# GpSimd adds the squares of the tokens, and the first key multiplications of two heads are interleaved by token tile

### Which function is being tuned?

```python
def rmsnorm(x, g):
    xf = x.astype(jnp.float32)
    y = xf * lax.rsqrt(jnp.mean(xf * xf, axis=-1, keepdims=True) + NORM_EPS)
    return (y * g.astype(jnp.float32)).astype(x.dtype)
...
    for layer in range(DEPTH):
        u = rmsnorm(h, norm_mix_g[layer])          # h: (1, 1040, 1024)
        proj = u @ w_in[layer]
        qa, ka, va, qr, kr, vr, gr_out, g_a, g_r = jnp.split(proj, SPLIT_POINTS, axis=-1)
...     # differential attention, retention, gates, h = h + merged @ w_out
        u = rmsnorm(h, norm_mlp_g[layer])
        h = h + jnp.square(jax.nn.relu(u @ w_up[layer])) @ w_down[layer]
    out = rmsnorm(h, final_norm_g)
    return out[:, N_META:]
```

### What was edited?

GpSimd adds the seven squared tiles, in a program of its own that waits for each square and for its own last sum; VectorE has no such additions left. And in the first quarter of the keys TensorE takes feature tile 0 for head 0, then for head 1, then tile 1 for head 0, then for head 1; before, it took tiles 0 and 1 for head 0 and then both for head 1.

```diff
--- before.py
+++ after.py
@@ -356,7 +356,7 @@
 
     "w_hi": "ScalarE rounded a tile", "w_lo": "VectorE worked out a tile's rest",
     "xt_hi": "ScalarE rounded transposed tokens", "sq_act": "ScalarE squared a tile of them",
-    "sq_sum": "VectorE added a tile's squares to tile 0's",
+    "sq_sum": "GpSimd added a tile's squares to tile 0's",
     "xq_in": "the own tokens are in", "own_sq": "ScalarE summed their squares",
     "xt_lo": "VectorE worked out their rest", "xo_gain": "VectorE put the gain on the own tokens",
     "xo_hi": "ScalarE rounded them", "xo_lo": "their rest is there",
@@ -745,13 +745,17 @@
                     pe.wait_ge(S["kf"], h)
                     pe.wait_ge(S["qT_lo"], 2)
                     pe.wait_ge(S["p_out"], 9)
-                w_h, w_l = weights(("K", h))
-                for k in (2 * q, 2 * q + 1):
+                if h < 2 and q == 0:
+                    pairs = ((0, 0), (1, 0), (0, 1)) if h == 0 else ((1, 1),)
+                else:
+                    pairs = ((h, 2 * q), (h, 2 * q + 1))
+                for head, k in pairs:
+                    w_h, w_l = weights(("K", head))
                     pe.wait_ge(S["xt_lo"], k + 1)
                     cols = slice(k * P, (k + 1) * P)
                     for n in range(3):
                         part = slice(n * PART, (n + 1) * PART)
-                        mm = passes(psum[:, KEY_BANKS[h == 1][n], 0:PART], w_h[:, cols], w_l[:, cols],
+                        mm = passes(psum[:, KEY_BANKS[head == 1][n], 0:PART], w_h[:, cols], w_l[:, cols],
                                     xt_hi[k][:, part], xt_lo[k][:, part], k == 0, k == KT - 1)
                 return mm
 
@@ -1310,6 +1314,15 @@
                     ended(*step)
                     run(step)
 
+        @block.gpsimd
+        def _(pool):
+            for k in range(1, KT):
+                pool.wait_ge(S["sq_act"], k + 1)
+                if k > 1:
+                    pool.wait_ge(S["sq_sum"], k - 1)
+                nc.gpsimd.tensor_tensor(xt_raw[:, 0, :], xt_raw[:, 0, :], xt_raw[:, k, :], ALU.add)\
+                    .then_inc(S["sq_sum"], 1)
+
         @block.vector
         def _(dve):
             links = [0]
@@ -1353,13 +1366,6 @@
                 dve.wait_ge(S[f"xt_in{k}"], 16)
                 dve.wait_ge(S["xt_hi"], k + 1)
                 low_of(xt_lo[k][:, :], xt_raw[:, k, :], g_mix[:, k:k + 1], xt_hi[k][:, :]).then_inc(S["xt_lo"], 1)
-
-            def add_squares(k):
-                dve.wait_ge(S["sq_act"], k + 1)
-                if k > 1:
-                    dve.wait_ge(S["sq_sum"], k - 1)
-                nc.vector.tensor_tensor(xt_raw[:, 0, :], xt_raw[:, 0, :], xt_raw[:, k, :], ALU.add)\
-                    .then_inc(S["sq_sum"], 1)
 
             def lambdas():
                 dve.wait_ge(S["const_in"], 16 * 3)
@@ -1630,15 +1636,11 @@
                 split_xt(k)
                 if k == 0:
                     low_part(dve, nc.vector, waiting.pop(0)).then_inc(S["w_lo"], 1)
-                if k >= 3:
-                    add_squares(k - 2)
             dve.wait_ge(S["xo_in"], 16)
             nc.vector.tensor_tensor(xo_gain[:, :, :], xo_raw[:, :, :], g_mix.unsqueeze(2).broadcast_to([P, KT, P]),
                                     ALU.mult).then_inc(S["xo_gain"], 1)
-            add_squares(KT - 2)
             dve.wait_ge(S["xo_hi"], 1)
             low(xo_lo[:, :, :], xo_gain[:, :, :], xo_hi[:, :, :]).then_inc(S["xo_lo"], 1)
-            add_squares(KT - 1)
             for i, step in enumerate(PLAN):
                 rests_until(2 * i)
                 if step in (("score", 3), ("score", 5)):
```

### What did one profiled run look like?

The page is one execution under the profiler, slowest core; times in us unless marked ns, Lnnn a source line. Parts: engine busy times, 40 slices in busy tenths (PEclk is TensorE's granted clock), DMA queues, the critical chain, the costliest instruction groups (busy, mean ns, idle before and its releaser), DMA issues.

```text
span 557.0 us, 7252 instructions; the slowest of 8 cores (549.8 to 557.0 us)
## 1 busy us (share of the span) xinstructions
PE 535.1 (96%) x2810; PEld 472.6 (85%) x2810; DVE 380.0 (68%) x505; ACT 314.1 (56%) x406; POOL 0.2 (0%) x4
## 2 busy tenths in 40 slices
PE   6999899999999999999899999999999899999995
PEld 5998689899999998998688877888897678888884
DVE  3996824184555878797789657425327779998985
ACT  5867413061444566575886574544227667868772
POOL 0000000000000000000000000000000000000000
PEclk9888878888888999999899999999999999999998
DMA  8999922301521044247785573584239999999980
GB/s 238 330 344 320 336 76 72 153 1 38 189 76 38 2 152 139 92 185 235 257 237 180 188 214 126 156 283 166 76 85 329 321 345 334 312 340 346 315 294 38
DMA packets 30562, 110.84 MB, mean 199 GB/s; under 512 B 3520, under 2 KB 3904, under 8 KB 30400
## 3 DMA queue, kind: packets, MB, share of 16 engines
q1 hardware_dynamic: 30384, 110.18, 60.2%
q10 hardware_dynamic: 144, 0.20, 0.1%
HBM read 109.84 MB, written 0.52 MB: 198 GB/s over the span
## 4 chain that ended last, share of the span: by engine, by line
PE 84%; DVE 6%; DMA 5%; ACT 2%; issue 2%; SPq 0%; ACTq 0%; DVEq 0%
PE psum L704 24%; PE psum L706 24%; PE psum L705 24%; DMA w_raw<-in_w 4%; PE psum L793 3%; PE psum L735 2%; PE psum L929 2%; PE psum L827 1%; PE psum L828 1%; DMA xt_raw<-in_xt 1%; PE psum L834 1%; PE psum L852 1%; DVE z L1425 1%; DVE ks L1340 1%; PE psum L848 0%
## 5 line engine op out<-in xcount | busy, mean ns | idle before, releaser
L1074 ACT ACTIVATE w_hi<-w_raw 128x1024 fp32r<-128x1024 f32 x168 | 173.8, 1057 | 86.0 <-DMA w_raw<-in_w 52.2
L692 DVE TENSOR_TENSOR w_lo<-w_raw,w_hi 128x1024 fp32r<-128x1024 f32 x161 | 189.3, 1218 | 43.7 <-ACT w_hi L1074 43.2
L704 PE MATMUL psum<-xt_hi,w_hi 128*128 128x348 f32 x192 | 65.0, 339 | 1.6 <-DVE xt_lo L1350 1.3
L705 PE MATMUL psum<-xt_lo,w_hi 128*128 128x348 f32 x192 | 64.5, 336 | 0.0
L706 PE MATMUL psum<-xt_hi,w_lo 128*128 128x348 f32 x192 | 64.5, 336 | 0.0
L704 PE MATMUL psum<-w_hi,xo_hi 128*128 128x512 f32 x96 | 41.7, 435 | 1.8 <-DVE w_lo L692 1.0
L706 PE MATMUL psum<-w_hi,xo_lo 128*128 128x512 f32 x96 | 41.1, 428 | 0.0
L704 PEld LDWEIGHTS psum<-xt_hi,w_hi 128*128 128x128 f32 x192 | 39.0, 203 | 2.3 <-issue 2.2
L705 PE MATMUL psum<-w_lo,xo_hi 128*128 128x512 f32 x96 | 40.9, 426 | 0.0
L705 PEld LDWEIGHTS psum<-xt_lo,w_hi 128*128 128x128 f32 x192 | 39.1, 204 | 0.0
L706 PEld LDWEIGHTS psum<-xt_hi,w_lo 128*128 128x128 f32 x192 | 39.1, 203 | 0.0
(11 more groups left out here) (209 smaller groups left out, 1099.3 us busy)
## 6 DMA issues: line engine op xcount, KB each, us to landing
w_raw<-in_w SPq DMA_DIRECT2D x184, 512.0 KB, 14.3
xt_raw<-in_xt SPq DMA_DIRECT2D x8, 522.0 KB, 11.8
x_raw<-in_w SPq DMA_DIRECT2D x8, 512.0 KB, 6.7
decay<-in_decay SPq DMA_DIRECT2D x1, 1504.0 KB, 6.9
bias<-in_dist SPq DMA_DIRECT2D x1, 522.0 KB, 3.2
xo_raw<-in_xo SPq DMA_DIRECT2D x1, 512.0 KB, 16.1
xq<-in_x_own SPq DMA_DIRECT2D x1, 512.0 KB, 17.5
xm_raw<-in_meta SPq DMA_DIRECT2D x1, 512.0 KB, 4.9
```

The costliest lines, as they stand in the source:

```text
L692: return engine.tensor_tensor(lo[:, :], raw[:, 0:lo.shape[-1]], hi[:, :].bitcast(F32), ALU.subtract)
L704: nc.tensor.matmul(out, st_hi, mv_hi, start=first, stop=False)
L705: nc.tensor.matmul(out, st_hi, mv_lo, start=False, stop=False)
L1074: return nc.scalar.activation(dst, src, func, scale=scale)
```

### How fast was the old version?

| | us |
|---|---|
| time, median of 3 runs (lowest to highest) | 556.96 (555.24 to 557.03) |
| the profiled execution's own time | 558.81 |
| its span on the slowest core (the cores: 549.8 to 557.0) | 557.0 |
| TensorE busy | 535.1 (96%) |
| VectorE busy | 380.0 (68%) |
| ScalarE busy | 314.1 (56%) |
| GpSimd busy | 0.2 (0%) |
| TensorE's share of the chain that ended last | 84% |
| DMA, mean | 199 GB/s |

### What happened to the run time?

Change in run time: +1.3%.

The changed kernel took 562.25 us (560.67 to 563.63, 4 runs) beside 556.1 us of the kernel before on the same chip (554.73 to 557.03, 4 runs): a ratio of 1.0126, 95% interval 1.0102 to 1.0150, so 1.3% slower, some 6 us. The profiled execution took 561.71 us, its span is 559.9 us on core 6, the slowest (552.3 to 559.9 us).

A forecast was written before the change was run, and what follows sets the result against it. It took TensorE to bound the kernel where the change acts; gains of 0 on the slowest core and 1 to 2 us on others were put at 0.5 us on the median, giving 556.4 us, range 554.6 to 558.0.

The forecast's parts named there:

- TensorE bounds this part: Core 2, the slowest, 10 to 90 us: TensorE waits only 1.3, 0.9 and 0.8 us.
- waits for no addition on the slowest core: Seven VectorE additions, 8.7 us in all, between token tiles and ahead of first query-weight rests: worth nothing on core 2.
- the order of the keys moves nothing on the slowest core: First keys: head 1's product with tile 0 fills a wait of at most 2.1 us on core 0; slowest core 0.
- the risk that the two engines slow each other: VectorE's token passes beside GpSimd's additions: should they slow, VectorE has 8.7 us to give; nothing added to the sum.
- a bound: VectorE's eight token-tile passes, ending at 27.3 us on core 2, could take some 1.8 times as long from 16 us.
- GpSimd's time for an addition: GpSimd's chain from 15.4 us, wanted at 47.1 us: seven additions may take 4.5 us each before TensorE's sums wait.
- The way to slower that the prediction named: GpSimd at 5.5 us an addition, chain ending near 54 us, TensorE waiting some 7 us: 562 us; slower had 0.12.

The follow-up runs named there:

- additions alone: The changed kernel with the old order of the keys, so only GpSimd's additions: 565.38 us beside 557.79 us of the kernel before.

### Why was the prediction wrong?

**The main cause.** GpSimd's seven additions and VectorE's passes can't run at the same time here. They take turns: beside an addition, a VectorE pass of 1.3 us is recorded with 3.3 us on the average and ends 1.1 us after GpSimd's instruction, and GpSimd's ends 2.3 us after VectorE's. VectorE got rid of seven additions of 1.25 us and got seven passes (five token tiles, the gain and the rest of the own tokens) that took 16.3, 3.4 and 2.2 us, some 22 us together, where they took about 9 us before. The first rest of a query weight (its low part, which VectorE works out) was begun at 40.2 us instead of 33.0 us, TensorE stood 6.0 us for it, and its sums for the norm began 7.4 us later (medians of the cores). Part of that is TensorE's clock: after the wait it was granted 0.50 of full speed from 40 to 44 us, where it had 0.81 before, and on the slowest core its next 15 products took 2.3 us more. With one column added instead of 1044 and all signals kept, the passes were back at 1.3 us and the loss was gone (the cores 1.4 us faster than before at a granted clock near 0.99); with GpSimd idle and VectorE put 7 us late by extra passes, the loss came back in full, 8.0 us at that clock. Measured for the change: 562.25 beside 556.1 us.

The Trainium skill, in "SBUF — State Buffer", section "SBUF: two separate sides", states this as an exclusive lock on a pair of memory ports that GpSimd shares with VectorE: a VectorE instruction with two inputs in this memory and a GpSimd instruction that reads it exclude each other, and the later one is fully blocked. The traces agree where they can: the ends alternate at 1.1 and 2.3 us, and a copying GpSimd instruction with one input stretched a pass from 1.23 to 2.08 us. A VectorE pass with one input beside GpSimd wasn't tried.

**What held, and how far.** The prediction said that TensorE bounds this part and waits for no addition on the slowest core, so that taking them off VectorE is worth nothing or little. In the trace that it read, with 0.81 of full speed granted from 28 to 48 us, that is so. It isn't so at every clock: with VectorE adding, the new order of the keys and full speed from 28 to 32 us, TensorE waited 2.0 to 3.3 us on all 8 cores for the first rest of a query weight, and with only one column added on GpSimd at most 0.8 us. That kernel ended 1.4 us ahead of the kernel before, no more than cores of one kernel differ. The prediction said that the order of the keys moves nothing on the slowest core: alone, it showed no difference that can be told from the spread.

**The step that failed.** The prediction did name the risk that the two engines slow each other, dismissed it with a bound and put it into its sum at nothing: the token passes could take some 1.8 times as long, since 8.7 us of VectorE's time had come free. They took 2.5 times as long (3.3 over 1.3 us), and the last ended 6.3 us later (33.6 and 27.3 us). The bound follows from the rows, but nothing said that the slowing would stay below it. By turns it can't: where two engines take turns, the 8.7 us aren't freed at all, because VectorE stands during GpSimd's additions, and these are longer. By turns, seven additions of 2.3 us hold back seven passes of 1.1 us: 7 x 3.4 = 23.8 us, and GpSimd's chain took 23.0 us. VectorE alone had needed 7 x 1.2 + 7 x 1.2, some 17 us, for both. That is a delay of 6 to 7 us, and 7.1 us was measured at the first rest of a query weight. That TensorE's clock drops after such a wait wasn't in the prediction either.

**GpSimd's time for an addition.** The prediction found none in the rows and allowed up to 4.5 us before the sums would wait. The chain ended at 39.2 us, well ahead of the 47.1 us at which the sums had begun before: GpSimd's own lateness cost nothing. The way to slower that the prediction named, a GpSimd that is late with the sum, came to the time that was measured (562 us) by a mechanism that didn't happen, so the agreement is chance. The Trainium skill, in "GPSIMD Engine Reference", section "3.1 Elementwise — side-by-side cycle accounting", gives 4497 ns for a float32 addition of 2048 elements, against 2293 ns on VectorE. Scaled to 1044 elements that is an estimate of 2.29 us, and the traces agree with 2.29 to 2.30 us for GpSimd's turn.

**What stays open.** In the first pair of traces the granted clock is 0.99 instead of 0.81 from 100 to 150 us and 0.87 instead of 1.00 from 450 to 500 us, so that the median core of the changed kernel was 5.6 us ahead near 415 us and 0.7 us behind at the end. The late VectorE, in later runs, brought no such course, so it isn't an effect of the delay that could be shown; why it came isn't settled. That the late rests cost 6.8 us (whole change) to 9.0 us (additions alone) on cores of one clock doesn't hang on it. How the cost divides between the wait and the slower clock after it, over the whole program, wasn't tried.

### What carries over to other kernels?

Before work goes from VectorE to GpSimd, ask what VectorE does in those microseconds. If its passes read two tensors from the same on-chip memory, as the splits of tokens and weights into a high part and a rest do here, it stands while GpSimd works, as the turns here show, and the move costs GpSimd's longer time instead of saving VectorE's: count the sum of both, 2.3 + 1.1 us a pair here, and see whether a rest that TensorE needs lies in it. GpSimd's work costs little where VectorE pauses for it: the copies, 0.92 us by their turns, fell mostly into VectorE's pauses of 0.7 us between the token passes and left the time unchanged; an addition of 2.3 us fits into no such pause. And a wait of TensorE can cost more than its length, since its clock can drop after it.

### What did the runs show of the hardware?

The duration in a record isn't the time an instruction needs: a VectorE pass of 1.3 us was recorded with 3.48 us because it holds the wait for GpSimd, and VectorE showed more busy time (385.5 us beside 380.0 us) for less work. The ends of the two engines' records, laid beside each other, show the turns; the busy share hides them. A GpSimd copy of 1044 columns was recorded with 1.30 us and took 0.92 us by its turn, beside the 2.3 us of an addition. And TensorE's clock dropped after the wait: on all 32 cores of the four traces in which TensorE stood 6.0 us or more for the first rest, the granted clock from 40 to 44 us was 0.50 to 0.61; on the 24 cores of the three in which it stood 0.8 us at most, it was 0.81 or 1.00. In the trace with waits of 2.0 to 3.3 us, 4 of the 8 cores fell, to 0.50 to 0.78 from 36 to 40 us.
